# Local stage of a hybrid attention and long-convolution layer: a convolution moved to the stage before, rotations, partner copies, a weight split and modulation sums placed at other jobs

**Trace summary.** How to read it: one execution, slowest core, us unless ns; L and a number is a source line. 1 busy time by engine, 2 the same in 40 slices (tenths; PEclk the granted TensorE clock), 3 DMA queues, 4 the chain that set the end, 5 groups by cost and what they waited for, 6 DMA issues and landing times. The chain is left out here.

```text
span 946.9 us, 13236 instructions; the slowest of 8 cores (935.3 to 946.9 us)
## 1 busy us (share of the span) xinstructions
PE 866.9 (92%) x5030; PEld 716.8 (76%) x5030; DVE 662.0 (70%) x1002; ACT 405.6 (43%) x674; POOL 400.5 (42%) x199
## 2 busy tenths in 40 slices
PE   3679999999998999999889889898998999999994
PEld 0257777677776666667689889777896999999994
DVE  4746598888985899999298578795634699755003
ACT  3546556645551332221153211365244656656332
POOL 2334304012020167767024302351342688885981
PEclk9968999999999988898989898999899988889997
DMA  8953030130214533224346966641732455555551
GB/s 230 301 175 103 23 100 24 45 90 22 68 46 117 175 90 106 72 65 144 132 165 170 291 208 208 196 129 35 281 110 69 156 176 170 170 176 168 178 167 45
DMA packets 53767, 127.67 MB, mean 135 GB/s; under 512 B 6185, under 2 KB 11953, under 8 KB 53704
## 3 DMA queue, kind: packets, MB, share of 16 engines
q1 hardware_dynamic: 44786, 105.21, 35.9%
q10 hardware_dynamic: 8918, 21.62, 7.5%
HBM read 119.00 MB, written 5.77 MB: 132 GB/s over the span
## 5 line engine op out<-in xcount | busy, mean ns | idle before, releaser
L1270 POOL TENSOR_TENSOR ring_w_lo<-ring_w_raw,ring_w_hi 128x1024 fp32r<-128x1024 f32 x74 | 180.3, 2449 | 83.8 <-ACT ring_w_hi L1265 83.0
L323 POOL TENSOR_TENSOR front_xsum<-front_xsum,front_sq 128x512 f32<-128x512 f32 (+1 forms) x35 | 47.0, 1343 | 168.7 <-ACT front_sq L510 164.7
L133 PE MATMUL front_bank<-front_act_hi,front_w_hi 128*128 128x512 f32 x256 | 111.3, 435 | 5.3 <-DVE front_act_lo L694 5.3
L1265 ACT ACTIVATE ring_w_hi<-ring_w_raw 128x1024 fp32r<-128x1024 f32 x74 | 77.9, 1057 | 71.7 <-DMA ring_w_raw<-in_w_down 32.4
L133 PE MATMUL up_acc<-ffn_hi,ring_w_hi 128*128 128x258 f32 x352 | 103.2, 293 | 1.3 <-POOL ring_w_lo L1270 0.9
L134 PE MATMUL up_acc<-ffn_lo,ring_w_hi 128*128 128x258 f32 x352 | 102.7, 292 | 0.0
L135 PE MATMUL up_acc<-ffn_hi,ring_w_lo 128*128 128x258 f32 x352 | 102.5, 291 | 0.0
L135 PE MATMUL front_bank<-front_act_hi,front_w_lo 128*128 128x512 f32 x256 | 102.1, 399 | 0.0
L134 PE MATMUL front_bank<-front_act_lo,front_w_hi 128*128 128x512 f32 x256 | 102.1, 399 | 0.0
L1027 PE MATMUL hy_own<-hy_x_own,hy_w_own 128*128 128x260 f32 x320 | 81.5, 415 | 4.2 <-DMA hy_w_own<-in_w_in 4.2
L1027 PEld LDWEIGHTS hy_own<-hy_x_own,hy_w_own 128*128 128x128 f32 x320 | 66.2, 208 | 24.1 <-issue 8.1
(11 more groups left out here) (353 smaller groups left out, 2211.1 us busy)
## 6 DMA issues: line engine op xcount, KB each, us to landing
ring_w_raw<-in_w_up SPq DMA_DIRECT2D x44, 512.0 KB, 3.5
loc_wm_and_sum<-in_w_mod SPq DMA_DIRECT2D x64, 256.0 KB, 4.1
ring_w_raw<-in_w_down SPq DMA_DIRECT2D x22, 512.0 KB, 4.2
hy_w_own<-in_w_in ACTq DMA_DIRECT2D x18, 512.0 KB, 3.6
front_wm<-in_w_mod SPq DMA_DIRECT2D x8, 1024.0 KB, 16.9
x_group<-in_x SPq DMA_DIRECT2D x24, 256.0 KB, 3.8
front_w_raw<-in_w_in SPq DMA_DIRECT2D x8, 512.0 KB, 14.8
loc_w_raw<-in_w_in ACTq DMA_DIRECT2D x8, 512.0 KB, 5.5
```

The source lines that it names most:

```text
L133: nc.tensor.matmul(out, w_hi, x_hi, start=first, stop=False)
L323: nc.gpsimd.tensor_tensor(out, out, sq[:, k % 2, 0:width(g)], ALU.add).then_inc(x_used, 1)
L1265: self.nc.scalar.activation(self.hi[:, slot, :, :], self.raw[:, slot, :, :] if there is None else there, ACT.Copy).then_inc(self.hi_done, 1)
L1270: self.nc.gpsimd.tensor_tensor(self.lo[:, slot, :, :], self.raw[:, slot, :, :] if there is None else there, self.hi[:, slot, :, :].bitcast ...
```

**Starting point.**

- time, median of 2: 953.88 us (952.91 to 954.85)
- profiled execution: its time: 948.65 us
- its span, slowest core (2): 946.9 us
- spans of the cores: 935.3 to 946.9 us
- PE busy: 866.9 us (92%)
- VectorE busy: 662.0 us (70%)
- ScalarE busy: 405.6 us (43%)
- GpSimd busy: 400.5 us (42%)
- mean granted TensorE clock, cores: 0.931 to 0.941

**Reference program.**

```python
sh_mix, sc_mix, g_mix, sh_ffn, sc_ffn, g_ffn = adaln(c, w_mod[layer], b_mod[layer], N_MOD)
...
h = modulate(rmsnorm(x, norm_mix_pre[layer]), sh_mix, sc_mix)
q, k, v, hy, gl = split_proj(h @ w_in_l + b_in_l)
...
y_na = neighbourhood_attention(axial_rope(q), axial_rope(k), v, q, k_c, v_c, na_rpb[layer])
...
# in hyena_branch: x0, x1, v are a width-3 convolution of hy
x0, x1, v = jnp.split(dwconv(hy, conv_w, conv_b), HYENA_ORDER + 1, axis=-1)
return x0 * long_conv(x1 * v, k_circ, skip)
```

**Modification.**

- The three-tap convolution of x0 (`x0_conv`) runs on VectorE in the spectral stage, between the scaling by `skip` and the reading of the inverse transform, and its result `x0` lies in memory that both stages see. Its product with `y_hy` comes ahead of the weighing of the pieces and no longer behind it.
- The rotations of the key columns come at pieces 12, 15, 36 and 46 (before: 0, 4, 16, 30), that of the queries at piece 58 (before: 40).
- The copies of the query partners are issued at job 13 (before: 8).
- Ahead of a key job, ScalarE splits the weight column of the slot that the present job frees, instead of one job later.
- TensorE takes the modulation sums at jobs 4, 7, 9, 12, 15, 18, 21, 23 (before: 9, 11, 13, 15, 17, 19, 21, 23); there are three buffers for them (before: 2) and six for the pieces (before: 5).

```diff
@@ spectral stage, VectorE
+            def x0_conv(n):
+
+                at = lambda name: vec[:, VEC[name] + 2 * KH + n:VEC[name] + 2 * KH + n + 1]
+                x, o = core.x0_proj[:, n, :], core.x0[:, n, :]
+                nc.vector.tensor_scalar(x[:, 0:2], x[:, 0:2], core.corec[:, EDGE:EDGE + 1], None, ALU.mult)
+                nc.vector.tensor_scalar(x[:, NQ - 2:NQ], x[:, NQ - 2:NQ], core.corec[:, EDGE + 1:EDGE + 2], None, ALU.mult).then_inc(x0_step, 1)
+                dve.wait_ge(x0_step, 3 * n + 1)
+                nc.vector.tensor_scalar(o, x[:, 1:LOCAL + 1], at("hy_w1"), at("hy_b"), ALU.mult, ALU.add).then_inc(x0_step, 1)
+                dve.wait_ge(x0_step, 3 * n + 2)
+                nc.vector.scalar_tensor_tensor(o, x[:, 0:LOCAL], at("hy_w0"), o, ALU.mult, ALU.add).then_inc(x0_step, 1)
+                dve.wait_ge(x0_step, 3 * n + 3)
+                nc.vector.scalar_tensor_tensor(o, x[:, 2:LOCAL + 2], at("hy_w2"), o, ALU.mult, ALU.add).then_inc(x0_done, 1)
+
+            dve.wait_ge(own_out, KH)
+            for n in range(KH):
+                x0_conv(n)
             for q in range(KH):
                 dve.wait_ge(scaled, q + 1)
                 dve.wait_ge(inv_mm, q + 1)
...
@@ local stage, constants
-    WM = 5
+    WM, SUMS = 6, 3
...
-        FIRST_SUM, ROTATE_AT = 2 * KH, (0, 4, 16, 30)
-        sums_at = {FIRST_SUM + (len(jobs) - FIRST_SUM) * (g + 1) // GROUPS - 1: g for g in range(GROUPS)}
+        ROTATE_AT, Q_ROTATE_AT, PARTNERS_AT = (12, 15, 36, 46), 58, 2 * KH + 5
+        sums_at = {job: g for g, job in enumerate((4, 7, 9, 12, 15, 18, 21, 23))}
...
@@ local stage, ScalarE
-                if j == 2 * KH:
-                    act.wait_ge(evac, j)
+                if j == PARTNERS_AT:
+                    act.wait_ge(evac, 2 * KH)
                     act.wait_ge(rotated, KH)
                     partners(q_partner, q, qp_in)
                 for c in range(ring.slots, len(order)):
                     if last_job[c - ring.slots] == j:
                         ring.load(act, c, d["w_in"][order[c]], j + 1)
 
-                while split < len(order) and last_job[split - ring.slots] < j:
+                long_next = j + 1 < len(jobs) and jobs[j + 1][0] == "k"
+                while split < len(order) and last_job[split - ring.slots] < j + long_next:
                     ring.split_hi(act, split)
                     split += 1
...
@@ local stage, VectorE
                 if kk == 0:
-                    if g >= 2:
-                        dve.wait_ge(mod_mm, g - 1)
+                    if g >= SUMS:
+                        dve.wait_ge(mod_mm, g - SUMS + 1)
...
-            for n in range(KH):
-                x0_conv(n)
+            tt(core.y_hy[:, :, :], core.y_hy[:, :, :], core.x0[:, :, :], ALU.mult)
             mine = lambda t: t[:, ds(REACH_AT, NQ)].unsqueeze(1).broadcast_to((P, KH, NQ))
             for n in range(PIECES):
                 if n in ROTATE_AT:
                     rotate(ROTATE_AT.index(n))
-                if n == PIECES // 2 + KD:
+                if n == Q_ROTATE_AT:
...
-            dve.wait_ge(x0_done, KH)
-            tt(core.y_hy[:, :, :], core.y_hy[:, :, :], x0[:, :, :], ALU.mult)
```

More of the change, by code:

```diff
@@ L922, in hyena_phase @@
         own_step, diag_own_done, diag_loc_done = sem("own_step"), sem("diag_own_done"), sem("diag_loc_done")
+        x0_step, x0_done = sem("x0_step"), sem("x0_done")
         own_in, cols, spread, own_scaled, own_done, own_mm, own_out = (
@@ L1200, in _ @@
             dve.wait_ge(y_done, KH)
+            dve.wait_ge(x0_done, KH)
             dve.wait_ge(diag_loc_done, 1)
@@ L1291, in local_phase @@
         rs_ctx = sb("rs_ctx", [P, CTX])
-        wm_and_sum, ones = sb("wm_and_sum", [P, WM + 2, BANK]), sb("ones", [P, 1])
+        wm_and_sum, ones = sb("wm_and_sum", [P, WM + SUMS, BANK]), sb("ones", [P, 1])
         wm, mod_sum = wm_and_sum[:, 0:WM, :], wm_and_sum[:, WM:, :]
-        x0 = sb("x0", [P, KH, LOCAL])
         q_rot = core.raw["q_rot"]
@@ L1317, in local_phase @@
             sem(n) for n in ("cols", "spread", "rs_copied", "scaled", "act_hi_done", "act_lo_done"))
-        q_biased, evac, rot_step, rotated, x0_step, x0_done = (
-            sem(n) for n in ("q_biased", "evac", "rot_step", "rotated", "x0_step", "x0_done"))
+        q_biased, evac, rot_step, rotated = (sem(n) for n in ("q_biased", "evac", "rot_step", "rotated"))
         columns = [("k", 0), ("k", 1), ("q", 0), ("q", 1), ("k", 2), ("q", 2), ("k", 3), ("q", 3)]
@@ L1421, in modulation @@
                 for n in range(PER):
-                    last = nc.tensor.matmul(ms[:, 0, PER * g + n:PER * g + n + 1], mod_sum[:, g % 2, ds(P * n, P)], ones[:, :], start=True, stop=True)
+                    last = nc.tensor.matmul(ms[:, 0, PER * g + n:PER * g + n + 1], mod_sum[:, g % SUMS, ds(P * n, P)], ones[:, :], start=True, stop=True)
                 last.then_inc(mod_mm, 1)
@@ L1574, in weigh @@
                 g, kk = divmod(n, KD)
-                out = mod_sum[:, g % 2, :]
+                out = mod_sum[:, g % SUMS, :]
                 dve.wait_ge(wm_in[n % WM], 16 * (n // WM) + 16)
                 if kk == 0:
-                    if g >= 2:
-                        dve.wait_ge(mod_mm, g - 1)
+                    if g >= SUMS:
+                        dve.wait_ge(mod_mm, g - SUMS + 1)
                     nc.vector.tensor_scalar(out, wm[:, n % WM, :], core.cond[:, kk, 0:1], None, ALU.mult).then_inc(mod_step, 1)
@@ L2407, in views @@
                     return [sb(t, *tensor) for tensor in tensors]
-            core.raw["kv"], = views(("kv", [P, KH * WIN + KEY_TILES * D_ATTN]))
+            core.raw["kv"], core.x0 = views(("kv", [P, KH * WIN + KEY_TILES * D_ATTN]), ("x0", [P, KH, LOCAL]))
             core.x1, core.ffn_hi, core.ffn_lo, core.rs_mix, core.col = views(
```

**After the run.** Run time went down by 1.1%.

The changed kernel takes 941.52 us (median of 16 runs) against 951.65 us (median of 15) for the kernel before, measured together: ratio 0.989, 95% interval 0.9861 to 0.9918, that is 10 us less. In the profiled execution the slowest core has a span of 941.4 us.

A forecast was written before the change was run, and what follows sets the result against it. TensorE was taken to set the local stage's pace, idle in a few gaps. Gaps and clock dips gave 3.4 + 3.1 + 2.0 + 5.2 = 13.7 us, less 2.5 us: about 11 us off 953.9, so 942.9 us, range 938 to 950 us.

The forecast's parts named there:

- the gap for an evacuation: Local stage: TensorE's 3.1 us gap goes once ScalarE asks for the query partners five jobs later, not behind a late rotation.
- The forecast gaps: TensorE's idle time in the local stage: 3.4 us for splits, 3.1 for an evacuation, 2.0 for a modulation sum, all removable.
- A dip of the clock behind each of the three long gaps: Local stage: granted clock falls after each long TensorE gap; 1.7 us read after the last, 5.2 us in all.
- The deduction of 2.5 us: Taken off the summed gain: a busier TensorE may get less clock, and the 0.9 us split gap may stay.
- costs nothing: The convolution, about 11 us in the local stage, fits into VectorE's 14.2 us wait in the spectral stage.
- the early job: Local stage: TensorE takes the first sum at job 4; with three buffers this should end VectorE's 10.7 us wait.
- Splitting the weights one column earlier: Local stage, ahead of a key job: removes the 2.5 us gap before the values, perhaps also the 0.9 us one.
- The forecast's strongest way to the slower side: ScalarE, waiting in job 0 for a weight load, evacuates and issues loads late; new TensorE gaps and dips, near 960 us.
- the 10.7 us wait: Local stage: VectorE's wait for TensorE to take the first sum; should go with job 4 and three buffers.
- VectorE then runs over 15 us ahead: Local stage: with the convolution moved and its wait gone, VectorE leads by over 15 us, closing TensorE's 2.0 us gap.

**Why the prediction was right.**

The main cause of the measured gain: the gaps in which TensorE stood in the local stage are closed, with the dips of the clock behind them. TensorE's idle time there falls from 11.4 to 4.2 us in the mean of the cores, and the stage from 131.0 to 121.5 us. The largest part is the gap for an evacuation. Before, ScalarE waited at job 8 until VectorE had rotated the last key column, and then issued the copies of the query partners; for 19 to 22 us it moved no result out of PSUM, TensorE ran out of banks and stood 2.4 to 3.9 us on every core. Now ScalarE issues these copies at job 13, goes at most 17 us in the changed kernel's two traces without moving a result, and the gap is gone, although the last key rotation ends later than before (99 to 105 us into the stage, before 91 to 94 us). Two kernels show what this is worth. Both have the convolution in the spectral stage, the weights split one job later, as before, and the sums taken at the old jobs; with the new places of the rotations and of these copies, and the added buffers, the stage takes 123.7 us, with the old ones 129.6 us. Of the 5.9 us between them 3.7 us are the wait for an evacuation and 2.1 us the clock. The earlier split and the new jobs of the sums together bring the remaining 2.6 us, down to 121.1 us. Each of these stage lengths is one trace.

Point by point:

- The time, 942.9 us forecast: 941.52 us measured, 10 us under before, where about 11 us were forecast. The gain lies in the local stage alone, as argued.
- TensorE sets the pace and its idle time is a few gaps: true. The forecast gaps were 3.4 us for weight splits, 3.1 us for an evacuation and 2.0 us for sums; the measured falls, means of the cores, are 3.0, 2.9 and 1.4 us.
- Issuing the copies of the query partners five jobs later should free ScalarE and close the gap for an evacuation: it closed, as above, and the later issue is the reading that fits, since the rotation that ScalarE waits for comes later and not earlier. These copies were never put back alone, so this part of the chain is argued from the traces.
- A dip of the clock behind each of the three long gaps, 5.2 us in all: this term was too large. It was read from one core, where all three gaps have their dip. In the mean of the cores the loss behind these gaps was 3.2 us and fell to 0.2 us; another 2 us of dips lie at the start of the stage, before and after. The mean loss in the whole stage happens to be 5.2 us as well.
- The deduction of 2.5 us for a busier TensorE with less clock: the loss at 0.81 rose by 2.6 us on that chip. But the size met doesn't make the reason right: on a chip without that stretch the stage took 121.1 us, as long as the 121.5 us with it. There TensorE, at full speed, waits 2.0 us for VectorE's sums instead of 0.8.
- The convolution "costs nothing" in the spectral stage: true, the stages ahead of the local one took 464.6 us after and 464.2 before. But its move alone gave ratio 0.9985: VectorE then stood 12 us at its first key rotation, for the copy of the partners. The forecast had no word on this wait. In the changed kernel the first two rotations come behind twelve and fifteen pieces, when their copies have landed.
- How late VectorE may be: with the first two rotations alone put back, the stage took 130.3 us and the kernel was no faster than before (ratio 1.0008, interval 0.9961 to 1.0056); with the convolution alone put back, 125.5 us. In both, TensorE stood for the first sum, which the change takes at job 4 and no longer at job 9: 7.3 to 8.3 us on all cores, and about 4 us on seven. The forecast put the early job down as a help and had no term for the price of a VectorE that is not ready for it. So these two runs show what the early job demands. They do not show what the convolution and the rotations would be worth without it.
- Splitting the weights one column earlier was to bring 2.5 to 3.4 us of gaps and a 1.7 us dip. With the split alone put back to its old job the local stage took the same 121.1 us: TensorE waited 2.1 us more for splits, but 1.6 us less for sums and 0.6 us less for an evacuation. The last is a gap that the early split itself makes, 1.5 to 1.8 us on three cores of eight: ScalarE waits for a weight load ahead of a split and moves the third key column out late. The forecast's strongest way to the slower side, up to 960 us, was ScalarE waiting for such a load; the mechanism is there, and small.
- "With the first sum at job 4 and three buffers the 10.7 us wait should go": it went, but neither was needed for the gain. With the old jobs of the sums the stage took 121.6 us, with two buffers 121.8 us. Nor did the wait cost TensorE anything that the runs show: with the split and the old jobs put back together VectorE waited 8.4 us in the mean, and the stage took 123.7 us.
- "VectorE then runs over 15 us ahead": it doesn't. On the slowest core its last piece ended at 588.13 us, and TensorE took the sum at 588.18 us; on five of the eight cores TensorE had waited for it. VectorE spends 10.5 us on that core waiting for the loads of its pieces. The two engines end the stage within a microsecond or two of each other, and this is why the smaller parts don't add up.

So the mechanism was right in the main, TensorE's gaps and the ScalarE chain behind the longest, and the closeness of the sum has luck in it: the dips' term was 2 us too large, the split's term shows nothing when it is undone alone, and the demand that job 4 makes on VectorE had no term. What stays open: the copies of the query partners, the later two key rotations, the query rotation and the sixth piece buffer were never undone alone, and the convolution and the first rotations were never put back with the first sum at job 9.

**What to carry to other kernels.**

Ask of a wait not only how long it is but when in the stage it stands: the same row of waits for sums meant the first sum in one kernel and the last in another. Where an engine issues copies behind a wait and also empties another engine's buffers, count how many buffers there are to live on meanwhile; issuing the copies some jobs later can be worth more than making what they wait for come earlier. Taking a result earlier makes its maker's start binding. Freed time of an engine that works off a list in order is worth nothing if the next entry waits for something else; put the entries that need no transfer first. Where two engines end a stage within a microsecond or two of each other, gains of parts can't be added: undo each part on the finished kernel. Compare a stage over all cores when a part is worth less than the spread of whole runs.

**What the runs showed of the hardware.**

VectorE slows while GpSimd works on the same memory. The 128x512 scaling of a piece takes 0.48 us alone and took 2.63 us at the start of the changed list, beside GpSimd's splits. The timeline of the changed kernel's slowest core, GpSimd and VectorE (start, duration, line, idle time ahead):

```profile
492.01 5.44 POOL L1288 TENSOR_TENSOR loc_w_lo<-loc_w_raw,loc_w_hi 128x1024 fp32r<-128x1024 f32 x2 [17.74 <-ACT loc_w_hi L1283]
492.56 2.63 DVE L1597 TENSOR_SCALAR loc_wm_and_sum<-loc_wm_and_sum,cond 128x512 f32<-128x512 f32 x1
```

The convolution met the same before: some 11 us in the local stage, with two of its steps at 2.51 us, and about 7 us in the spectral stage, where the same steps take 0.49 us. In the changed kernel other operations of VectorE run beside the splits instead. The eight operations that start a sum, before and after, slowest cores (count, busy us, mean ns, idle us ahead):

```profile
L1580 DVE TENSOR_SCALAR loc_wm_and_sum<-loc_wm_and_sum,cond 128x512 f32<-128x512 f32 x8 | 3.9, 482 | 11.1 <-PE loc_ms L1422 10.7 <-DMA loc_wm_and_sum<-in_w_mod 0.4
L1597 DVE TENSOR_SCALAR loc_wm_and_sum<-loc_wm_and_sum,cond 128x512 f32<-128x512 f32 x8 | 8.1, 1014 | 0.4 <-DMA loc_wm_and_sum<-in_w_mod 0.4
```

VectorE's busy time in the stage, mean of the cores, fell from 107.7 us to 96.9 us with the convolution moved alone, and only to 104.9 us in the changed kernel. The Trainium skill, GPSIMD Engine Reference, section "Specifications", says that GpSimd's interfaces to this memory are shared with VectorE; by that, these rows agree.

The granted clock has a middle level. In the first two traces it stands at 0.81 for stretches of 9 to 34 us in the local stage, under unbroken matmuls, and ends there as well; in the traces from the other chips hardly at all, but for two cores of one run. The Trainium skill, TensorE: Matmul & The Clock Gate, section "Seeing it yourself", names a limiter that takes a whole die to 13/16 of the clock once three of its cores run dense matmuls; 13/16 is 0.8125, and the level agrees. The extent does not: with the sums at the old jobs cores 6 and 7 stand at 0.81 for over 100 us of the stage, and cores 4 and 5 of the same die not at all, and here the measurement decides. That this limiter is the cause no run here shows.

A short gap can be enough for a dip, and a longer one need not bring it. With the split one job later, windows of core 1: length, busy us of PE, PEld, DVE, ACT, POOL, granted clock, DMA share, GB/s.

```profile
522.00:524.00 2.00, 1.65 (x16) 1.56 (x14) 2.00 (x2) 0.62 (x2) 1.78 (x1) 1.00 0.83 245
524.00:526.00 2.00, 1.38 (x9) 1.38 (x10) 1.79 (x3) 0.00 (x0) 0.57 (x1) 0.84 1.02 399
526.00:528.00 2.00, 2.00 (x11) 2.00 (x11) 1.79 (x3) 1.06 (x1) 0.83 (x1) 0.50 1.07 307
528.00:530.00 2.00, 2.00 (x16) 2.00 (x15) 2.00 (x1) 0.39 (x1) 1.65 (x1) 0.80 1.05 286
```

One microsecond of idle time brings a loss of 0.32 + 1.00 + 0.40 = 1.7 us, as much as stands behind the 2.0 us gap of the kernel before (0.42 + 1.00 + 0.30); 0.50 is 1.2 of 2.4 GHz. A gap of 0.94 us in the kernel before, ending at 507.95 us, brought none at once, and on core 3 of that kernel gaps of 1.9 and 2.4 us, 70 and 95 us into the stage, brought none either.
